# A decoder trunk with gathered experts: the norm that closes a group of gathers is cut in pieces between the next group's first rows, and its reciprocal root is found on VectorE

## The edit

Three things are changed. The norm after groups 0, 1 and 2 (not the last) is done in pieces in the first four batches of the next group: the last row and the residual after the first two dot products, TensorE's sum after the next two, then the statistics, the scaling, and gain and shift, one piece to a batch. TensorE's broadcast of gain and shift moves from before the old group's last row to after the next group's first score product. And all 14 reciprocal roots are computed on VectorE from an integer guess and three Newton turns (11 dependent instructions); ScalarE no longer does Ln and Exp for them.

```diff
 def gather_steps(g):
     placed = []
+    if g:
+        before = ((g - 1) // 2, (g - 1) % 2)
+        placed += [(NORM_AT[i], (kind, *before)) for i, kind in enumerate(("rows", "measured", "scaled_rows", "shifted"))]
...
-    out[-1].append(("rows", g // 2, g % 2))
+    if g == 3:
+        out[-1].append(("rows", g // 2, g % 2))
     return out
...
 SCORES_AT = (0.3, 2.0, 8.0)
+NORM_AT = (0.4, 0.5, 1.0, 1.5)
...
         # ScalarE
-            def rsqrt_start(n):
-                rs_n[0] += 1
-                eng.wait_ge(rs_asked, rs_n[0])
-                did(eng.activation(rs_y[:, 0:n], rs_in[:, 0:n], ACT.Ln))
-                did.wait()
-                eng.activation(rs_y[:, 0:n], rs_y[:, 0:n], ACT.Exp, scale=-0.5).then_inc(rs_said, 1)
...
         # VectorE
             def rsqrt(source, n, out, scale, eps):
-                rs_n[0] += 1
-                eng.tensor_scalar(rs_in[:, 0:n], source, scale, eps, ALU.mult, ALU.add).then_inc(rs_asked, 1)
-                eng.wait_ge(rs_said, rs_n[0])
-                did(tt(rs_t[:, 0:n], rs_y[:, 0:n], rs_y[:, 0:n], ALU.mult))
-                did.wait()
-                did(tt(rs_t[:, 0:n], rs_t[:, 0:n], rs_in[:, 0:n], ALU.mult))
-                did.wait()
-                did(eng.tensor_scalar(rs_t[:, 0:n], rs_t[:, 0:n], -0.5, 1.5, ALU.mult, ALU.add))
-                did.wait()
-                did(tt(out, rs_y[:, 0:n], rs_t[:, 0:n], ALU.mult))
-                did.wait()
+                a, y, r = rs_in[:, 0:n], rs_y[:, 0:n], rs_t[:, 0:n]
+                did(eng.tensor_scalar(a, source, scale, eps, ALU.mult, ALU.add))
+                did.wait()
+                did(eng.tensor_scalar(y.bitcast(I32), a.bitcast(I32), -0.5, RSQRT_BITS, ALU.mult, ALU.add))
+                did.wait()
+                for turn in range(3):
+                    did(eng.scalar_tensor_tensor(r, y, -0.5, y, ALU.mult, ALU.mult))
+                    did.wait()
+                    did(tt(r, r, a, ALU.mult))
+                    did.wait()
+                    did(eng.scalar_tensor_tensor(out if turn == 2 else y, r, 1.5, y, ALU.add, ALU.mult))
+                    did.wait()
...
-            def layer_norm(which, layer, t):
+            def measured(t):
                 # bn_stats of both halves, bn_aggr
...
+            def scaled_rows(t):
                 # rsqrt, then (x - mean) * root
...
+            def shifted(which, layer, t):
                 # times gain, plus shift, from PSUM
...
+            def with_residual(g):
+                eng.wait_ge(vector_rows, BATCHES * (g + 1))
+                did(eng.scalar_tensor_tensor(acc[:, :], xtile(g % 2), ALPHA, acc[:, :], ALU.mult, ALU.add))
+                did.wait()
+
+            def summed_rows(g):
+                eng.wait_ge(tensor_rows, BATCHES * (g + 1))
+                tt(xtile(g % 2), acc[:, :], banks[:, 0:D], ALU.add).then_inc(sums_taken, 1)
+                eng.wait_ge(sums_taken, g + 1)
+
             for g in range(4):
-                xt = xtile(g % 2)
                 for i, steps in enumerate(gather_steps(g)):
                     dot_rows(g, i)
                     if i:
+                        if i == 1 and g:
+                            summed_rows(g - 1)
                         add_row(g, i - 1)
+                    elif g:
+                        add_row(g - 1, BATCHES - 1)
+                        with_residual(g - 1)
                     for st in steps:
                         step(*st)
-                add_row(g, BATCHES - 1)
-                eng.wait_ge(vector_rows, BATCHES * (g + 1))
-                did(eng.scalar_tensor_tensor(acc[:, :], xt, ALPHA, acc[:, :], ALU.mult, ALU.add))
-                did.wait()
-                eng.wait_ge(tensor_rows, BATCHES * (g + 1))
-                tt(xt, acc[:, :], banks[:, 0:D], ALU.add).then_inc(sums_taken, 1)
-                eng.wait_ge(sums_taken, g + 1)
-                layer_norm("ffn", g // 2, g % 2)
+            add_row(3, BATCHES - 1)
+            with_residual(3)
+            summed_rows(3)
+            layer_norm("ffn", 1, 1)
```

More of the change, by code:

```diff
@@ L7 @@
 U32 = mybir.dt.uint32
+I32 = mybir.dt.int32
 ALU = mybir.AluOpType
@@ L26 @@
 LEVELS = 7
+RSQRT_BITS = float(0x5f3759df)
 RING = 8
@@ L470, in yoco_deltanet_dilated_peer @@
         act = sem("scalar_step")
-        rs_asked = sem("rsqrt_asked")
-        rs_said = sem("rsqrt_said")
         sil_in = sem("conv_done")
@@ L970, in _ @@
             did = Steps(eng, act)
-            rs_n = [0]
             def copy_out(key, out, in_=None, func=ACT.Copy):
@@ L995, in keys @@
                 eng.activation(half(dec, f), half(dec, f), ACT.Exp).then_inc(dec_out, 1)
-            def scaled(t, f):
-                rsqrt_start(8)
             def summed(t, f):
@@ L1007, in gated @@
             def gated(t, f):
-                if f == 0:
-                    rsqrt_start(HEADS)
                 copy_out(("oT", t, f), half(oT, f))
@@ L1095, in step @@
                     keys(a, b)
-                elif kind == "scaled":
-                    scaled(a, b)
                 elif kind == "betas":
@@ L1105, in step @@
                     gated(a, b)
-                elif kind == "normed":
-                    rsqrt_start(1)
                 elif kind == "mixed":
@@ L1323, in layer_norm @@
                 did.wait()
+            def scaled_rows(t):
+                xt = xtile(t)
                 rsqrt(mv[:, 1:2], 1, rs_t[:, 8:9], 1.0, LN_EPS)
@@ L1326, in layer_norm @@
                 did.wait()
+            def shifted(which, layer, t):
                 for i in range(4):
                     key = ("gb", which, layer, t, i)
-                    xs = xt[:, (i % 2) * SLICE:(i % 2 + 1) * SLICE]
+                    xs = xtile(t)[:, (i % 2) * SLICE:(i % 2 + 1) * SLICE]
                     eng.wait_ge(*ps.full(*key))
@@ L1334, in layer_norm @@
                 wait_normed(eng, which, layer, t)
+            def layer_norm(which, layer, t):
+                measured(t)
+                scaled_rows(t)
+                shifted(which, layer, t)
             def normed(layer, t):
@@ L1501, in step @@
                     normed(a, b)
+                elif kind == "measured":
+                    measured(b)
+                elif kind == "scaled_rows":
+                    scaled_rows(b)
+                elif kind == "shifted":
+                    shifted("ffn", a, b)
                 elif kind == "started":
```

## The program it belongs to

```python
def layer_norm(x, g, b):
    mu = jnp.mean(x, -1, keepdims=True)
    var = jnp.mean(jnp.square(x - mu), -1, keepdims=True)
    return (x - mu) * lax.rsqrt(var + LN_EPS) * g + b

def block(xb):                                   # 128 tokens
    qh = (xb @ w_query).reshape(128, 8, 2, 128)
    sc = einsum('thcd,hckd->thck', qh, sub_keys)
    ...                                          # two top-16 choices give 16 experts for each of 8 heads
    act = gelu(einsum('thkd,td->thk', u_tab[idx], xb))
    return einsum('thk,thkd->td', gate * act, v_tab[idx])

for layer in range(2):
    x = layer_norm(ALPHA * x + mixer(x), ...)
    x = layer_norm(ALPHA * x + peer_ffn(x), ...)
```

## Where the time went without the edit

| | before |
|---|---|
| time, median of 3 | 1949.68 us |
| the profiled execution | 1955.94 us, span 1954.1 us |
| PE (TensorE matmul) busy | 1407.6 us (72%) |
| DVE (VectorE) busy | 1384.2 us (71%) |
| ACT (ScalarE) busy | 563.4 us (29%) |
| POOL (GpSimd) busy | 589.6 us (30%) |
| gathers' DMA queue | 536.90 MB, 67.9% of 16 engines |
| chain that ended last | DMA 34%, DVE 28%, PE 22%, issue 10%, ACT 3% |

### Profiler output for the unedited kernel

How to read it: one execution, slowest core, us unless ns; L and a number is a source line. 1 busy time by engine, 2 the same in 40 slices (tenths; PEclk the granted TensorE clock), 3 DMA queues, 4 the chain that set the end, 5 groups by cost and what they waited for, 6 DMA issues and landing times.

```text
span 1954.1 us, 15777 instructions
## 1 busy us (share of the span) xinstructions
PE 1407.6 (72%) x4730; PEld 783.4 (40%) x4730; DVE 1384.2 (71%) x2905; ACT 563.4 (29%) x1439; POOL 589.6 (30%) x516
## 2 busy tenths in 40 slices
PE   8988855766676689679768679958868666655565
PEld 7766443443433344434334254544334333311111
DVE  2544278799987865594687876486478878898876
ACT  2322125222232222241152222243134232221221
POOL 0000032344442322242143322133234234444451
PEclk9989887878887899889988689979989777877776
DMA  5240298999999899999999989999999979999995
GB/s 193 114 172 1 96 394 331 371 364 400 347 393 392 319 423 426 421 359 423 424 403 423 362 343 425 424 370 383 424 419 404 421 304 391 409 384 399 394 423 215
DMA packets 86948, 688.13 MB, mean 352 GB/s; under 512 B 9664, under 2 KB 9920, under 8 KB 12624
## 3 DMA queue, kind: packets, MB, share of 16 engines
q0 software_dynamic: 73728, 536.90, 67.9%
q1 hardware_dynamic: 13136, 150.21, 18.7%
HBM read 686.03 MB, written 1.05 MB: 352 GB/s over the span
## 4 chain that ended last, share of the span: by engine, by line
DMA 34%; DVE 28%; PE 22%; issue 10%; ACT 3%; POOL 2%; SPq 0%; DVEq 0%; ACTq 0%; POOLq 0%
DMA ring<-peer_uv,idx 32%; PE banks L674 13%; DVE acc L1545 7%; DVE ring L1534 7%; PE banks L948 4%; PE banks L801 3%; POOL ring L651 2%; DVE cand L1187 2%; DVE arena L1187 2%; DMA wbuf<-shared_w_kv 1%; PE banks L812 1%; DVE expert L1424 1%; DVE topi L1352 1%; DVE scores L1355 1%; PE banks L664 1%
## 5 line engine op out<-in xcount | busy, mean ns | idle before, releaser
L651 POOL DMA_INDIRECT ring<-peer_uv,idx x512 | 589.4, 1151 | 1331.3 <-DVE acc L1545 884.1
L948 PE MATMUL banks<-ring,diag 128*128 128x512 f32 x1024 | 618.7, 742 | 303.3 <-ACT diag L1152 291.9
L1534 DVE CUSTOM_DVE_ANT_0 ring<-ring,x_rows 128x1024 f32<-128x1024 f32 x512 | 614.6, 1222 | 294.8 <-DMA ring<-peer_uv,idx 290.5
L948 PEld LDWEIGHTS banks<-ring,diag 128*128 128x128 f32 x1024 | 217.2, 231 | 623.2 <-ACT diag L1152 416.7
L1545 DVE SCALAR_TENSOR_TENSOR acc<-ring,wts,acc 128x1024 f32<-128x1024 f32 x252 | 323.3, 1283 | 12.2 <-ACT wts L1147 11.8
L674 PE MATMUL banks<-wbuf,xT 128*128 128x512 f32 x640 | 291.1, 609 | 12.3 <-DMA wbuf<-shared_w_kv 6.7
L1145 ACT ACTIVATE gel<-dots 128x2 f32<-128x2 f32 x256 | 51.9, 203 | 821.2 <-DVE dots L1534 820.9
L674 PE MATMUL banks<-xT,wbuf 128*128 128x128 f32 (+1 forms) x1344 | 206.8, 318 | 27.6 <-DVE x_rows L1187 23.7
L674 PEld LDWEIGHTS banks<-xT,wbuf 128*128 128x128 f32 x1344 | 193.8, 203 | 50.0 <-issue 37.5
L674 PEld LDWEIGHTS banks<-wbuf,xT 128*128 128x128 f32 x640 | 123.3, 196 | 166.0 <-issue 148.4
L976 ACT ACTIVATE arena<-banks 128x512 f32<-128x512 f32 (+2 forms) x128 | 75.2, 598 | 233.3 <-PE banks L674 150.9
(11 more groups left out here) (147 smaller groups left out, 945.7 us busy)
## 6 DMA issues: line engine op xcount, KB each, us to landing
wbuf<-shared_w_kv SPq DMA_DIRECT2D x24, 2048.0 KB, 11.8
wbuf<-peer_w_query SPq DMA_DIRECT2D x15, 2048.0 KB, 11.8
wbuf<-attn_w_q SPq DMA_DIRECT2D x12, 2048.0 KB, 11.7
wbuf<-dn_w_in SPq DMA_DIRECT2D x8, 2048.0 KB, 8.4
ring<-peer_uv,idx POOLq DMA_INDIRECT x512, 10.1
wbuf<-attn_w_out SPq DMA_DIRECT2D x4, 2048.0 KB, 12.0
ring<-dn_w_out SPq DMA_DIRECT2D x2, 2048.0 KB, 15.2
sub_keys_t<-peer_sub_keys SPq DMA_DIRECT2D x16, 256.0 KB, 7.8
```

The lines of the kernel that those rows point to most:

```text
L651: eng.indirect_dma_start(row(q), None, uv_tab[g // 2], bass.IndirectOffsetOnAxis(ap=idx[:, at:at + 1], axis=0))\
L948: ins = eng.matmul(banks[:, c * SLICE:(c + 1) * SLICE], lhsT=diag[:, (turn % DIAGS) * P:(turn % DIAGS + 1) * P], rhs=row(q)[:, D + c * SLI ...
L1534: eng.tensor_tensor_reduce(up, up, xtile(g % 2), 1.0, 0.0, ALU.mult, ALU.add, dots[:, k:k + 1]).then_inc(dotted, 1)
```

## On the chip

New time over old: 0.987, so faster.

| | before | after |
|---|---|---|
| time, median of 4 | 1951.04 us | 1923.04 us |
| ratio, 95% interval | | 0.987, 0.985 to 0.989 |
| the profiled execution | 1955.94 us, span 1954.1 us | 1924.26 us, span 1922.5 us |
| gathers' DMA queue, share of 16 engines | 67.9% | 68.9% |
| ScalarE busy, instructions | 563.4 us, 1439 | 506.6 us, 1371 |

A forecast was written before the change was run, and what follows sets the result against it. In the later groups the gathers' DMA sets the pace and stalls at the three seams. 16 of 18.9 us idle time regained plus perhaps 4 us from the roots sum to 20 us, so 1930 us, range 1917 to 1942.

The forecast's parts named there:

- The gain lies in DMA's idle time at the seams: Where one later group follows another, the gathers' DMA stalls: 4.9, 7.7 and 6.3 us idle, 18.9 in all.
- What delays the first odd row is TensorE's score product, held by PSUM banks that the norm reads; freeing it brings the row 6.5 us earlier: First seam: score product starts only at 665.53, first odd row added by 678.99; after the change 672.4, some 6.5 us earlier.
- well before: At the first seam, VectorE adds the new group's first even row well before TensorE's first odd row at 672.4.
- query and score product: First seam, TensorE: 11.7 us (665.53 to 677.26), counted towards the first odd row at 672.4.
- the last row with its diagonal: First seam, TensorE: 3.3 us from 652.08 for the old group's last diagonal and its row.
- the broadcast: First seam, TensorE: 3.6 us for gain and shift, now following the new group's score product.
- the first odd row: First seam, TensorE: 1.7 us for the new group's first odd row, ending the count at 672.4.
- The last row no longer waits for the broadcast: First seam: TensorE broadcasts gain and shift for 3.62 us before the last row; after the change that wait goes.
- 16 of 18.9 us of idle time come back: Three seams between groups: 16 of DMA's 18.9 us idle time go, since DMA is full again right behind each.
- A root is some 0.6 us shorter, 14 times, and 4 us of it are on the path: Each reciprocal root loses a 1.78 us wait, gains six 0.16 us instructions; perhaps 4 us count in opening, first group, end.
- ScalarE's saved table loads are mostly off the path: ScalarE no longer loads tables for the roots; this saving was taken as mostly off the path.
- The way to a slower time: Seams: first dot products wait for unlanded rows, norm pieces delay four batches' releases; 1960 us; slower by over 0.2%: chance 0.04.

## Afterwards

### Why the prediction was right in time and missed a step

The kernel went from 1951.04 to 1923.04 us. **The main cause is that the norm runs in pieces behind the new group's first rows, its broadcast with it**: with the pieces alone, and ScalarE's reciprocal roots put back, the kernel took 1927.02 us beside 1951.21 for the kernel before, 24 of the 28 us. With the roots alone on VectorE it took 1946.42 us, 5 us less than before; the two shares add up to 29 of the measured 28. In the kernel before, VectorE did the whole norm ahead of the new group's first dot products. GpSimd could refill the eight-slot ring only after the first row of the new group was added, 12.9 to 13.5 us after its last issue at each of the three seams, where one group follows another, and DMA was busy for 0.51, 0.23 and 0.37 of a stretch of 10 us behind it. In the changed kernel that wait is 2.6 us and DMA's share at the seams is 1.0. Taking the norm's statistics five times showed it from the other side: where the norm was whole, some 18.6 us of added VectorE work cost 17 us; in pieces they cost 2 us by the ratios to the kernel before and 6 by the differences.

Point by point:

- *The gain lies in DMA's idle time at the seams.* Right; that idle time is gone.
- *What delays the first odd row is TensorE's score product, held by PSUM banks that the norm reads; freeing it brings the row 6.5 us earlier.* This is the step that failed, in naming the cause: what emptied the DMA queues was VectorE's norm, done whole, with a wait for TensorE's sum ahead of it, before the new group's first row. The trace of the kernel before had it: at the first seam GpSimd waited 12.89 us for VectorE's first row and only then 5.26 for TensorE's. With the gain and shift in banks that the score product doesn't use, and nothing else changed, the time was 1948.22 us beside 1951.21: 3 us. The query product then ran during the norm and ended at 665.4 us, but ScalarE copied it out only at 670.2, since in its order the weights of the new group's first batch stand before that copy, and they need dot products that VectorE took after the norm. VectorE's own first row still came 13.5 us after the last issue. The banks and ScalarE's order were two holds with one origin, the place of the norm on VectorE. The prediction looked at one of them, and named VectorE's first row only as coming "well before". That the time fell all the same was luck as far as this step goes: the change takes the norm out of VectorE's way to its first row and off TensorE's banks at once. When the first odd row comes was forecast well, but by errors that cancel. From the end of the old group's last odd row but one to the end of the new group's first, TensorE took 26.9 us before; 20.3 were counted for after, and 20.2 came (643.49 to 663.66). Of the terms, query and score product took 9.0 us instead of 11.7, the last row with its diagonal 2.3 instead of 3.3, the broadcast 5.4 instead of 3.6, and the first odd row 3.5 instead of 1.7.
- *The last row no longer waits for the broadcast.* Right. At the three seams of the kernel before, VectorE stood 1.60, 5.30 and 2.27 us waiting for TensorE's last odd row, which the broadcast preceded; in the changed kernel it takes the sum there without a wait. The waits at the second and third seam (start us, us; idle before and what ended it):

```profile
1123.53 1.22 DVE L1187 TENSOR_TENSOR x_rows<-acc,banks 128x1024 f32<-128x1024 f32 x1 [5.30 <-PE banks L948]
...
1588.90 1.22 DVE L1187 TENSOR_TENSOR x_rows<-acc,banks 128x1024 f32<-128x1024 f32 x1 [2.27 <-PE banks L948]
```

- *16 of 18.9 us of idle time come back.* Too low: with the pieces alone 24 us came back (19 to 30 by the interval). The idle time was read from one stretch of 10 us for each seam; at the second seam the stretches beside it (1110 to 1120 and 1140 to 1150 us, DMA shares 0.87 and 0.93) held 2 us more. Nor does the idle time read there bound the gain: in the profiled executions the changed kernel's lead grows by 24.7 us over the three seams.
- *A root is some 0.6 us shorter, 14 times, and 4 us of it are on the path.* Right. In the last norm the root, from its first instruction to the scaling that uses it, took 2.71 us before (1945.01 to 1947.72) and 2.13 after:

```profile
1913.90 0.15 DVE L1177 TENSOR_SCALAR rs_in<-mv 128x1 f32<-128x1 f32 x1
1914.09 0.15 DVE L1179 TENSOR_SCALAR rs_y<-rs_in 128x1 int32<-128x1 int32 x1
...
1915.83 0.16 DVE L1186 SCALAR_TENSOR_TENSOR rs_t<-rs_t,rs_y 128x1 f32<-128x1 f32 x1
1916.03 0.81 DVE L1315 TENSOR_SCALAR x_rows<-x_rows,mv,rs_t 128x1024 f32<-128x1024 f32 x1
```

  With the roots alone the kernel took 1946.42 us beside 1951.21, ratio 0.9978 (0.9961 to 0.9994): 1 to 8 us.
- *ScalarE's saved table loads are mostly off the path.* Right: with the roots on VectorE and ScalarE still loading the tables and doing Ln and Exp on constants that nobody reads, the kernel took 1945.93 us, against 1946.42 without that work.
- *The way to a slower time: VectorE's first dot products wait for rows that haven't landed and so hold up the old group's last row.* Both happen: VectorE's second dot product of the new group waits 1.71 us at the first seam, and the old group's last even row, added behind it, lets GpSimd wait 2.37 us. The cost is small, since six rows of the new group had been issued by then: DMA's share was 0.98 and 1.00 in the two stretches around it.

The range of 1917 to 1942 us held the time, 1923.04, although the gain at the seams was some 8 us larger than counted. What was not tried: the whole norm merely put behind the new group's first dot products, or the broadcast in its old place with pieces; so how the 24 us divide between the order on VectorE and the moved broadcast is open. VectorE's three waits for TensorE's last odd row come to 9.2 us in the kernel before, and to 6.0 to 15.9 in the profiled executions of the other kernels with the whole norm; as an estimate, the moved broadcast's share is no more than that.

The Trainium skill's page "Perfetto Trace Analysis", section "Optimization Strategy", says that where the most-contended engine changes over time, interleaving such regimes may improve performance. This case's trace agrees: with VectorE's norm laid between the new group's rows, DMA's share at the three seams rose from 0.51, 0.23 and 0.37 to 1.0.

### What to carry to other kernels

Where a full buffer ring waits for an engine's first consuming step, put that engine's closing work of the old group behind this step, not before it; then the closing work is mostly hidden by the loads under way, even if it has become longer (of 18.6 us added here, 2 to 6 were paid). Before blaming the last wait of a chain (here a bank), ask what the next engine in order would do if that wait were gone: of two holds with one origin, removing one alone brought 3 us here. And read a gain that two single profiles show away from the change as scatter until a kernel without the change there has been timed.

### What the runs showed of the hardware

- A long wait in the middle of VectorE's work did not empty the DMA queues while the ring's rows were in flight: with ScalarE's roots inside the pieces VectorE waited 25.8 us in all for them (longest 7.1), against 10.7 us (longest 1.8) in the kernel before over the same groups, and DMA's share at the seams was still 1.01 to 1.04.
- 11 dependent VectorE instructions on one column took 2.13 us, each 0.15 to 0.16 us with some 0.03 us between: less than the 2.71 us with the trip to ScalarE and back, of which 1.78 us were waiting (one table load of 1.28 us in it) beside five such instructions.
- Where ScalarE did the roots, Ln followed by Exp loaded a table twice for each of the 14, 1.283 us a load. The Trainium skill's page "ScalarE: Activation LUTs", section "Table sets: the hidden batching unit", has Ln then Exp share one set and one load. The trace differs, and shows that the set picked here for Ln was not kept for Exp.
